# Unsplit fp32 weights in column groups of TensorE for the second block of a two-block model, and a ring of 19 slots

**Profiler page.** One profiled execution on the slowest core, in us unless ns is written; L12 is line 12 of the kernel. 1 busy time (PEld: TensorE's weight loads), 2 busy tenths in 40 slices (PEclk: granted clock), 3 DMA queues, 4 the chain that ended last, 5 costly groups with the idle time before them and its releaser, 6 DMA issues.

```text
span 659.0 us, 9339 instructions; the slowest of 8 cores (647.9 to 659.0 us)
## 1 busy us (share of the span) xinstructions
PE 567.1 (86%) x3695; PEld 447.0 (68%) x3695; DVE 424.4 (64%) x664; ACT 308.1 (47%) x486; POOL 157.0 (24%) x124
## 2 busy tenths in 40 slices
PE   7899999998999999999998899888877735765666
PEld 3899786884999999999995898667733423111111
DVE  3977654447766667444448968789978863944342
ACT  5649643437555555444435547545664603020002
POOL 0100000000000000000002325765354563876540
PEclk9998999899999999999998999787799976998979
DMA  8763421231479965766562445793487558899992
GB/s 261 249 204 107 128 65 64 77 121 61 128 211 292 275 217 182 203 187 193 185 199 95 129 165 169 245 281 99 128 249 261 169 133 280 255 328 328 315 332 76
DMA packets 35469, 125.98 MB, mean 191 GB/s; under 512 B 4226, under 2 KB 5122, under 8 KB 35298
## 3 DMA queue, kind: packets, MB, share of 16 engines
q1 hardware_dynamic: 25778, 91.14, 45.0%
q0 software_dynamic: 9216, 33.56, 15.8%
q10 hardware_dynamic: 432, 0.69, 0.3%
HBM read 125.24 MB, written 0.13 MB: 190 GB/s over the span
## 4 chain that ended last, share of the span: by engine, by line
PE 57%; DVE 21%; DMA 9%; issue 5%; POOL 4%; ACT 2%; another core or an unknown queue 1%; DVEq 0%; SPq 0%; ACTq 0%; POOLq 0%
PE ps L428 12%; PE ps L430 12%; PE ps L429 12%; DVE DEEP_LOW L1360 5%; DMA DEEP<-in_w_up,plain 4%; PE ps L943 3%; PE ps L817 3%; DVE plain L1604 2%; DMA DEEP<-in_w_down,plain 2%; DVE raw_low L1360 2%; DVE W L1360 2%; PE ps L617 2%; PE ps L828 1%; DMA raw<-in_w_in 1%; POOL DEEP L2050 1%
## 5 line engine op out<-in xcount | busy, mean ns | idle before, releaser
L1360 DVE TENSOR_TENSOR W<-raw,W 128x1024 fp32r<-128x1024 f32 x101 | 122.9, 1223 | 94.1 <-ACT W L964 94.1
L964 ACT ACTIVATE W<-raw 128x1024 fp32r<-128x1024 f32 x118 | 123.2, 1054 | 80.5 <-PE ps L430 61.6
L428 PE MATMUL ps<-XH,W 128*128 128x256 f32 (+1 forms) x360 | 103.7, 288 | 2.4 <-DVE W L1360 2.4
L429 PE MATMUL ps<-XL,W 128*128 128x256 f32 (+1 forms) x360 | 103.4, 287 | 0.0
L430 PE MATMUL ps<-XH,W 128*128 128x256 f32 (+1 forms) x360 | 102.9, 286 | 0.0
L943 PE MATMUL ps<-DEEP,plain 128*32 128x512 f32 x112 | 59.9, 680 | 34.6 <-DMA DEEP<-in_w_up,plain 13.1
L1967 POOL MEMSET plain<- 128x36 f32 x1 | 0.1, 134 | 329.4 <-DVE X L1534 329.4
L428 PE MATMUL ps<-F1H,W 128*128 128x256 f32 x256 | 71.5, 279 | 0.0
L429 PE MATMUL ps<-F1L,W 128*128 128x256 f32 x256 | 71.5, 279 | 0.0
L430 PE MATMUL ps<-F1H,W 128*128 128x256 f32 x256 | 71.5, 279 | 0.0
L428 PEld LDWEIGHTS ps<-XH,W 128*128 128x128 f32 x360 | 69.1, 192 | 3.1 <-issue 2.6
(11 more groups left out here) (346 smaller groups left out, 1229.7 us busy)
## 6 DMA issues: line engine op xcount, KB each, us to landing
raw<-in_w_ff SPq DMA_DIRECT2D x64, 512.0 KB, 4.9
DEEP<-in_w_own SPq DMA_DIRECT2D x45, 512.0 KB, 7.1
raw<-in_w_in SPq DMA_DIRECT2D x17, 512.0 KB, 6.1
raw<-in_w_own SPq DMA_DIRECT2D x17, 512.0 KB, 6.2
raw<-in_w_xb SPq DMA_DIRECT2D x12, 512.0 KB, 4.3
raw<-in_w_out SPq DMA_DIRECT2D x8, 512.0 KB, 3.4
raw<-in_w_kv SPq DMA_DIRECT2D x4, 512.0 KB, 3.4
plain1a<-in_memT SPq DMA_DIRECT2D x1, 1024.0 KB, 15.1
```

Source lines behind the costliest of these rows:

```text
L428: e.matmul(out, wh, xh, start=first, stop=False, skip_group_check=shared)
L429: e.matmul(out, wh, xl, start=False, stop=False, skip_group_check=shared)
L964: e.activation(parts_at(u)[0], source(u), ACT.Copy).then_inc(s["hi"], 1)
L1360: e.tensor_tensor(low_, source(u), high_, ALU.subtract).then_inc(s["lo"], 1)
```

**Timings so far.**

- median of 3 runs: 660.76 us (656.75 to 686.09)
- the profiled execution: span of the slowest core: 659.0 us (cores 647.9 to 659.0)
- granted TensorE clock, mean of the cores: 0.927 to 0.941
- busy: PE, PEld, DVE, ACT, POOL: 567.1, 447.0, 424.4, 308.1, 157.0 us
- DMA of one core: 125.98 MB, mean 191 GB/s
- gathers (software queue): 33.56 MB

**Computes.**

```python
def second_block(x, ...):
    h = concatenate([meta, x], axis=1)
    u = rmsnorm_2(h, norm_mix_w)
    z, xbc, dt_raw, conf_in = split(u @ w_in)        # conf_in: gated-conv input, 2 x 1024
    y_ssd = ssd_mixer(z, xbc, dt_raw, ...)
    y_conf = conformer_conv(conf_in, ...)            # a * sigmoid(g), 31 taps, layer norm, silu
    h = h + concatenate([y_ssd, y_conf], axis=-1) @ w_out
    h = h + peer_ffn(rmsnorm_2(h, norm_ffn_w), ...)
    return rmsnorm_2(h, norm_final_w)[:, N_META:]

def peer_ffn(x, w_query, sub_keys_1, sub_keys_2, w_down, w_up):
    q = x @ w_query                                  # 8 heads of 256
    ...                                              # two top-16, then top-16 of their sums: 128 picks a token
    u = w_down[ib]; act = gelu(einsum("td,thkd->thk", xb, u)) * gb
    v = w_up[ib];   return einsum("thk,thkd->td", act, v)
```

**Patch.** The gated-conv input, output and query products read the fp32 weights as they land. Tokens are no longer split either: 64, 32 and 32 stationary columns. Unit c uses column group c of 2 or 4 for its first half and a shifted group for its second, so that a bank of 512 columns holds 2 or 4 partial sums at different partitions. The fold adds all groups (128 rows). The picks' second products do the same in 4 groups, which adds a copy and a fold at the end. The high and low parts, their copies and their buffers go; the six slots of `W` that they used become six more slots of the ring (19), of which down gathers get 8 and up gathers 10. Two down gathers now share one semaphore; a few semaphores are merged, and table loads write to different columns.

```diff
-POOL_LOW = [U_XB + m for m in (5, 7, 9, 11)] + [U_GLU + m for m in (2, 5, 8)] + [U_OUT + m for m in range(2, 32, 3)]
+POOL_LOW = [U_XB + m for m in (5, 7, 9, 11)]
-NRING = NDEEP + NRAW
+NWIDE = 2 * NSLOT
+NRING = NDEEP + NRAW + NWIDE
+GLU_ROWS = 64
-NU_SLOT, NV_SLOT = 5, 8
+NU_SLOT, NV_SLOT = 8, 10
...
+        spare = tensor(again, "spare", [128, NWIDE, 1024])
...
                 elif u < NRING:
-                    e.wait_ge(*low_made(NU - NRAW + u - NDEEP))
+                    at = (u - NDEEP - NRAW) // 2
+                    e.wait_ge(s["unit"], max(v for v in range(NU) if v % NSLOT == at) + 1)
...
-            def split_unit(u, banks, x, first, last):
-                e.wait_ge(*low_made(u))
+            def tiled_unit(u, banks, x, c, n):
+                weights_own(own_number(u))
+                m = x.shape[1]
+                places = 128 // m
                 for half_ in range(2):
-                    for part in range(2):
-                        t = e.matmul(ps[banks[half_]][0:x.shape[1], :], x, parts_at(u)[part][:, 512 * half_:512 * half_ + 512],
-                                     start=first and part == 0, stop=last and part == 1)
+                    at = m * ((c + half_ * places // 2) % places)
+                    t = e.matmul(ps[banks[half_]][at:at + m, :], x, ring(own_number(u))[:, 512 * half_:512 * half_ + 512],
+                                 start=c < places, stop=c >= n - places, skip_group_check=True)
                 t.then_inc(s["unit"], 1)
...
-                    split_unit(U_GLU + 8 * half_ + c, (2, 3), XGHL[:, c, :], c == 0, c == 7)
+                    tiled_unit(U_GLU + 8 * half_ + c, (2, 3), XG[:, c, 0:GLU_ROWS], c, 8)
...
-                split_unit(U_OUT + c, (3, 2), YHL[:, c, :], c == 0, c == 15)
+                tiled_unit(U_OUT + c, (3, 2), CV[:, c, :] if c < 8 else YC[:, c - 8, :], c, 16)
...
-                split_unit(U_WQ + c, ((3, 2), (0, 1))[c // 8], HHL[:, c % 8, :], c % 8 == 0, c % 8 == 7)
+                tiled_unit(U_WQ + c, ((3, 2), (0, 1))[c // 8], HG[:, c % 8, :], c % 8, 8)
...
                 for half_ in range(2):
-                    t = e.matmul(ps[(3, 5)[half_]][0:OWN, :], A[:, i % (2 * BATCH), :],
-                                 ring(up_slot(i))[:, 512 * half_:512 * half_ + 512], start=i == 0, stop=i == PICKS - 1)
+                    at = OWN * ((i + 2 * half_) % 4)
+                    t = e.matmul(ps[(3, 5)[half_]][at:at + OWN, :], A[:, i % (2 * BATCH), :],
+                                 ring(up_slot(i))[:, 512 * half_:512 * half_ + 512], start=i < 4, stop=i >= PICKS - 4,
+                                 skip_group_check=True)
...
+            for half_ in range(2):
+                at = OWN * half_
+                e.wait_ge(s[("fo_a", "fo_v")[half_]], 6)
+                e.matmul(ps[7][at:at + OWN, :], token_of, PESUM[:, 512 * half_:512 * half_ + 512], start=True, stop=True,
+                         skip_group_check=True).then_inc(s["fold"], 1)
```

More of the change, by code:

```diff
@@ L103 @@
 MIX_ORDER = [0, 1, 3, 2, 4, 5, 6, 7]
-SEMS = ("one_set d_x0 d_x1 d_v2 d_c1 d_cst d_vec d_mem d_sm d_out d_own_c id16 mask "
+SEMS = ("one_set d_x0 d_x1 d_v2 d_c1 d_cst d_vec d_mem d_sm d_out d_own_c mask "
         "hi lo lo_p unit sq ssum rs ri nt nh nl mt mn_h mn_l "
@@ L109 @@
         "wo yg yn xa f_relu f_sq f_hi f_lo "
-        "meta_h meta_l pads window xb xi xc xs wd_h wd_l dts dt_mm dt_a dt_v selw "
+        "meta_h meta_l pads window xb xi xc xs dts dt_mm dt_a dt_v "
         "own cx "
@@ L114 @@
         "ln ln_s "
-        "yh yl fo_a fo_v fold h2 row_mm nr xr xt2 qs sk_mm sk_a "
+        "fo_a fo_v fold h2 row_mm nr xr xt2 qs sk_mm sk_a "
         "tk ge_a gate_v idx u_dot hid aw up "
@@ L152, in build @@
         raw_low = sb("raw_low", [128, NRAW, 1024], F32R)
+        again = stack()
+        spare = tensor(again, "spare", [128, NWIDE, 1024])
+        again.close()
         W = sb("W", [128, NSLOT, 2, 1024], F32R)
@@ L200, in build @@
         P2 = stack()
[L201 to L204, removed]
+        DEEP = tensor(right, "DEEP", [128, NDEEP, 1024], F32, "right")
         plain2 = tensor(P2, "plain2", [128, 21000])
@@ L226, in build @@
         QS = plain2[:, 12 * 275:12 * 275 + 512].rearrange("p (a b) -> p a b", b=OWN)
[L228 to L232, removed]
+        GFOLD = tensor(P2, "GFOLD", [128, 1024])
+        PESUM = GFOLD
         FOLDW = tensor(P2, "FOLDW", [128, WIDE])
-        HHL = tensor(P2, "HHL", [128, 8, 2 * OWN], F32R)
         P2.close()
@@ L241, in build @@
         d_raw = [ctx.enter_context(nc.semaphore(f"d_raw{i}")) for i in range(NRAW)]
-        d_down = [ctx.enter_context(nc.semaphore(f"d_down{i}")) for i in range(NU_SLOT)]
+        d_down = [ctx.enter_context(nc.semaphore(f"d_down{i}")) for i in range(NU_SLOT // BATCH)]
         d_up = [ctx.enter_context(nc.semaphore(f"d_up{i}")) for i in range(NV_SLOT)]
+        d_wide = [ctx.enter_context(nc.semaphore(f"d_wide{i}")) for i in range(NWIDE)]
         d_deep = [ctx.enter_context(nc.semaphore(f"d_deep{i}")) for i in range(NDEEP)]
@@ L271, in parts_at @@
         def parts_at(u):
-            if u < NU:
-                return W[:, u % NSLOT, 0, :], W[:, u % NSLOT, 1, :]
-            return W[:, (u - NU) % NHIGH // 2, (u - NU) % 2, :], ring_low(own_number(u))
+            return W[:, u % NSLOT, 0, :], W[:, u % NSLOT, 1, :]
         def low_made(u):
@@ L288, in ring @@
             k = u % NRING
[L289 to L294, removed]
+            if k < NDEEP:
+                return DEEP[:, NDEEP - 1 - k, :]
+            return raw[:, raw_slot(k), :] if k < NDEEP + NRAW else spare[:, k - NDEEP - NRAW, :]
         def own_number(u):
@@ L300, in source @@
         def source(u):
-            return raw[:, u % NRAW, :] if u < NU else ring(own_number(u))
+            return raw[:, u % NRAW, :]
         def ring_sem(k):
-            return d_deep[k] if k < NDEEP else d_raw[raw_slot(k)]
+            if k < NDEEP:
+                return d_deep[k]
+            return d_raw[raw_slot(k)] if k < NDEEP + NRAW else d_wide[k - NDEEP - NRAW]
         def ring_landed(k, n):
-            before = 0 if k < NDEEP else len(range(raw_slot(k), NU, NRAW))
+            before = len(range(raw_slot(k), NU, NRAW)) if NDEEP <= k < NDEEP + NRAW else 0
             return ring_sem(k), 16 * (before + n)
@@ L367, in load_own @@
                     e.wait_ge(s["unit"], U_XB)
+                elif u < NDEEP + NRAW:
+                    e.wait_ge(*low_made(NU - NRAW + u - NDEEP))
                 elif u < NRING:
-                    e.wait_ge(*low_made(NU - NRAW + u - NDEEP))
+                    at = (u - NDEEP - NRAW) // 2
+                    e.wait_ge(s["unit"], max(v for v in range(NU) if v % NSLOT == at) + 1)
                 else:
@@ L571, in scores @@
                     e.wait_ge(s["d_cst"], 16)
-                    e.wait_ge(s["mask"], 1)
-                    e.wait_ge(s["id16"], 1)
+                    e.wait_ge(s["mask"], 2)
                 if n == 12:
@@ L718, in tensor_program @@
                 if m == 7:
-                    e.wait_ge(s["wd_l"], 1)
+                    e.wait_ge(s["meta_l"], 3)
                     for k in range(8):
@@ L747, in step_sizes @@
                 e.wait_ge(s["dts"], 1)
-                e.wait_ge(s["selw"], 1)
+                e.wait_ge(s["meta_l"], 3)
                 for k, at in enumerate((0, 16, 144)):
@@ L824, in fold @@
                 e.wait_ge(s["fo_v"], n + 1)
-                k = 2 * WIN if src is GFOLD else 2 * OWN
                 for m in range(8):
                     out = ps[banks[m // 4]][:, WIDE * (m % 4):WIDE * (m % 4) + WIDE]
-                    t = e.matmul(out if src is GFOLD else wide(out), src[0:k, 128 * m:128 * m + 128], sum_parts,
+                    t = e.matmul(out if src is GFOLD else wide(out), src[:, 128 * m:128 * m + 128], sum_parts,
                                  start=True, stop=True)
@@ L833, in fold_own @@
             def fold_own(n, banks):
-                fold(n, banks, FOLD, rows(token_of[0:2 * OWN, :], WIDE // OWN))
+                fold(n, banks, FOLD, rows(token_of, WIDE // OWN))
             def glu(half_):
                 for c in range(8):
-                    split_unit(U_GLU + 8 * half_ + c, (2, 3), XGHL[:, c, :], c == 0, c == 7)
+                    tiled_unit(U_GLU + 8 * half_ + c, (2, 3), XG[:, c, 0:GLU_ROWS], c, 8)
             step_sizes()
@@ L850, in tensor_program @@
             e.wait_ge(s["pads"], 8)
-            fold(0, (0, 1), GFOLD, FOLDW[0:2 * WIN, :])
+            fold(0, (0, 1), GFOLD, FOLDW[:, :])
             glu(1)
@@ L858, in tensor_program @@
             e.wait_ge(s["ga"], 4)
-            fold(1, (0, 1), GFOLD, FOLDW[0:2 * WIN, :])
+            fold(1, (0, 1), GFOLD, FOLDW[:, :])
             z(1)
@@ L883, in tensor_program @@
             for c in range(16):
-                if c % 8 == 0:
-                    e.wait_ge(s["yh"], c // 8 + 2)
-                    e.wait_ge(s["yl"], c // 8 + 2)
```

(83 more changed lines are left out.)

28 lines of the change are left out of this document (removed).

**Predicted.** The prediction took splitting work on VectorE, not TensorE, to bound the kernel from about 400 us. Savings of 37 us before the first gather, 6 us in the gathers and 5 us in the tail took 661 to 613 us, range 598 to 636.

**Outcome.** The kernel now needs 6.2% less time.

The changed kernel takes 620.32 us (median of 4 runs, 618.34 to 623.02) beside 661.35 us before: a ratio of 0.9375, 95% interval 0.9345 to 0.9404. On another chip, later, it took 617.88 to 634.12 us (median 629.57), ratio 0.9529 (0.9495 to 0.9563).

What follows compares the result with a forecast made beforehand.

Steps and rivals of the forecast that it cites:

- The stretch up to the first gather: From about 400 us to the first gather: without splitting, the first gather moves from 531 us to about 494 us, 37 us.
- The gated input and convolution: Gated inputs and convolution, before the output products: dropping the splitting of weights saves 18 us.
- The output product: Output products, between the convolution and the queries: dropping the splitting of weights saves 15 us.
- The queries: Query units, last before the first gather: dropping the splitting of weights saves 4 us.
- TensorE pays little: Unsplit 512-column products: column groups overlap, as 128-column records already do at 56 ns apiece, so TensorE loses little time.
- The transfers of the own weights, behind 19 slots: Last query units: with splitting gone, weight loads behind the ring's 19 slots set them, 1.6 us per 0.52 MB transfer.
- the two terms for the gathers: From the first gather to the end: 6 us from deeper queued gathers and 5 us from a shorter tail.
- Eighteen gather slots for 6 us: Gathers, some 113 us for 33.56 MB: eighteen slots instead of 13 let them queue deeper, saving 6 us.
- A tail shorter by 5 us: End of kernel: TensorE's 15.69 us over eight picks shrinks to the transfers' end plus about 4 us, saving 5 us.
- The strongest way to be slower: Units and picks: column groups do not overlap, TensorE pays 2 us each instead of 1, 675 us; chance of slower 0.02.

**Why the prediction was right, and where it missed.**

The main cause of the measured gain: before, making low parts of the weights on VectorE paced the work from 400 us to the first gather (14.9% of the chain of waits from 370 us on, 43 us), and with unsplit weights in column groups neither VectorE nor TensorE holds it up for so long. The first gather (rows of `w_down`) is issued at 493.2 us instead of 530.1 us (median of the cores), 36.9 us of the 38.0 us by which the median core's span shrank (652.0 to 614.0 us). Unsplit weights bring nothing without the groups. With products and picks in one group and the old ring of 13 slots the kernel took 661.7 and 665.1 us beside 659.5 us for the kernel before; with the ring of 19 slots, and groups for the picks alone, 660.1 us. The same eight units of weights take TensorE 13.88 us in one group and 7.02 us in two. The reverse, groups with the weights still split, was not run. The six more ring slots are worth about 12 us of this: with the groups and a ring of 13 slots, 96.0 us passed from the first gated-input unit to the first gather, and 84.1 us with 19.

- **The stretch up to the first gather: forecast 37 us, measured 36.9 us** (36.4 us between the slowest cores, whose parts follow). The sum is better than its parts. The gated input and convolution were to give 18 us; the output product starts 13.2 us earlier (462.6 us instead of 475.8 us), although the core after entered the stretch 3.4 us later, so the stage itself gave 16.6 us (52.5 us instead of 69.1 us from its first unit). TensorE was the limit there for the first 40 us, busy 20.00 of 20 us in both stretches from 400 to 440 us. The output product was to give 15 us and gave 19.6 us, from its start to the first query unit 12.3 us instead of 31.9 us. The queries were to give 4 us and gave 3.6 us, 20.1 us instead of 23.7 us.
- **"TensorE pays little": held, through the groups.** The forecast drew it from score products of 128 columns that already overlapped before. For 512 columns a unit takes 1.74 us in one group, 0.88 us in two, and weight loads of successive four-group units start 0.43 us apart. The Trainium skill, TensorEngine Tiling (Array Packing), section Theoretical Speedup, gives up to twice where a small dimension is at most 64, and up to four times where it is at most 32. The trace agrees, with 1.98 for 64 stationary columns and 4.0 for 32.
- **The transfers of the own weights, behind 19 slots, were to set the last query units: in small part.** In the changed kernel the 32-column units waited only 2.8 us for weights. With the ring at 13 slots they waited 7.0 us, a transfer of weights held 12.96 us of the chain of waits, the first gather went out at 499 to 507 us, and the kernel took 627.5 us. The forecast gave the ring no term of its own here; it is worth 12 us, more than the two terms for the gathers together.
- **Eighteen gather slots for 6 us: wrong.** This step failed. With 5 and 8 gather slots in the changed kernel the ratio to the kernel before was 0.9538, with 8 and 10 slots 0.9529 on the same chip, intervals overlapping, and from the first gather to the end a median core took 121.5 and 121.1 us. The 263 GB/s of the stretch from 550 to 580 us before was read as a lack of slots, but it was that of the slowest core: in the same stretch of the same execution the eight cores moved 263 to 331 GB/s, four of them 327 or more, all with 13 slots.
- **A tail shorter by 5 us: not shown to give anything.** TensorE's 15.69 us over eight picks did become 1.07 us, and copy, fold and add came to about 2.5 us. But 15.69 us was the slowest core's alone; on the other seven cores before, that queue was 10.47 or 10.60 us. And the forecast let the transfers end where their full rate ends. After 600 us they carried 111 and then 19 GB/s, and the last gather landed at 609.2 us. With the picks' products put back into one group, the last 10.47 us were TensorE's again, and from the first gather to the end the median core took 121.0 us, as against 121.4 us.
- **Both gather terms together** gave 2.2 us (123.6 to 121.4 us in the median core) and not 11 us. The base was read from the slowest core alone, whose 127.6 us were 4 us over the median. Other kernels here lie 2 to 3 us apart in this stretch without a known cause (118.7 us with the products in one group, ring of 19), so the 2.2 us are at the edge of what these traces can tell.
- **The strongest way to be slower, no overlap of groups, 675 us: did not come.** Its price was also too high: without groups a unit costs 1.74 us and not 2 us, and the kernels without groups in the products took 660.1 to 665.1 us.

The forecast of 613 us was 7 us under the 620.3 us measured; the 9 us of the gathers that did not come are more than that.

**What to carry to other kernels.**

With few stationary columns, a product whose weights are the moving data can use the whole fp32 weight at no more TensorE time than a split one (0.88 or 0.43 us a unit here, beside about 1 us), if each contraction step writes to another column group of the same bank; one fold adds the groups. Before taking preparation work off one engine, price what the next engine then pays for the same units: unsplit weights alone were worth nothing here. More slots for prefetched weights paid 12 us once TensorE took a unit faster than a transfer of 1.6 us (an estimate: 0.52 MB at 329 GB/s) could bring the next, and nothing before that. A queue of matmuls at the end of a kernel hides how late the last transfers land, and the stretch of one core, the slowest, overstates what a later stage can give back.

**What the runs showed of the hardware.**

- Column groups overlapped without a visible cost for changing them: eight units took 13.88 us in one group and 7.02 us in two, and with four a unit came every 0.43 us (3.4 us for eight), while the mean duration of a record stayed at 592 to 600 ns in all three. Only the distance between starts tells them apart.
- During the gathers the granted clock fell to 0.50, the 1.2 GHz level, with TensorE busy 7.27 of 20 us, where it was 0.94 before with 17.65 of 30 us. It cost little, since TensorE waited for gathers: with the picks in one group the clock stood at 0.83 to 0.91 in the four stretches from 520 to 600 us, and the median core was no faster from the first gather to the end (121.0 us against 121.4 us).
- The last gathers land late. The transfers took 0.27 and 0.05 of the 16 DMA engines' time in the two stretches after 600 us, so at the end less than one engine's worth (0.05 x 16 = 0.8). Which engine it was, no view here shows. The Trainium skill, DMA: Bandwidth & Descriptors, section Latency and other measured facts, says that engines 7 and 15 are usually slower than the others, and names as a best guess the rings of descriptors that GpSimd's transfers use; no run here shows whether that is the case.
- With the splitting gone, GpSimd's products of 128x62 took 390 ns instead of 638 ns (8 of them), and VectorE's 128x272 steps 611 to 630 ns, by core, instead of 804 ns. It goes with the splitting and not with the groups or the ring: in the kernel with unsplit weights alone, in one group and with 13 slots, they took 388 to 392 ns and 627 to 630 ns. Which of its instructions slowed them, no run isolated. The Trainium skill, GPSIMD Engine Reference, section Specifications, says that the two engines share their interfaces to SBUF, with contention when VectorE's instruction reads two inputs there, as the low parts did; the numbers fit it and do not prove it.
